# Three up-projection units run in two column parts, the first part while the last tile of tokens is normalised

## The chip, the cores and the metric

The kernel runs on the eight cores of one Trainium2 chip. Each core works alone on its own 344 tokens (342 that it keeps and one neighbour on either side); there is no traffic between cores. The metric is the device time of the slowest core in microseconds (us), the median of several executions. A core has five engines with instruction queues of their own: TensorE (PE in the profile, PEld for its weight loads), VectorE (DVE), ScalarE (ACT), GpSimd (POOL) and SyncE (SP), which here only issues DMA transfers. They meet through semaphores.

## The reference

An encoder block: a layer norm, a wide input projection, two mixers side by side (gated linear attention with 4 heads, neighbourhood attention with 8), the output projection, a residual with layer norm, a gated MLP with a three-token convolution, and a last residual with layer norm. Cut to the part around the change:

```python
mix = jnp.concatenate([o_gla, o_na], axis=-1) @ w_out[l]
x = layer_norm(DEEPNORM_ALPHA * x + mix, ln1_g[l], ln1_b[l])
f = conv_gated_mlp(x, w_up[l], conv_w[l], conv_b[l], w_down[l])
x = layer_norm(DEEPNORM_ALPHA * x + f, ln2_g[l], ln2_b[l])

def conv_gated_mlp(x, w_up, conv_w, conv_b, w_down):
    h = x @ w_up                                   # 1024 -> 5632
    zero = jnp.zeros_like(h[:, :1])
    h_prev = jnp.concatenate([zero, h[:, :-1]], axis=1)
    h_next = jnp.concatenate([h[:, 1:], zero], axis=1)
    h = h_prev * conv_w[0] + h * conv_w[1] + h_next * conv_w[2] + conv_b
    a, gate = jnp.split(h, 2, axis=-1)
    return (jax.nn.silu(gate) * a) @ w_down
```

## The kernel before

**Tiles and precision.** The 344 tokens of a core (M) are three tiles of 128, 128 and 88 rows (TILE; tile 2 is the short one). Every large product is made of three matmuls (three_pass, lines 110 to 112): each operand is held as a rounded high part and a low part, the remainder, and high times high, high times low and low times high add up in PSUM.

**Weights.** They come in units of 128x1024 numbers. SP loads unit n into one of three raw buffers (load_w, line 439) once the unit three places earlier has its low part. ACT copies the high part (split_hi, line 425), POOL subtracts to get the low part (split_lo, line 432), and the pair lies in one of four places of w_split until PE has used it. The eight units of the output projection are U_OUT to U_OUT+7 (the last four have places of their own in mid_r), the 44 up units begin at U_UP.

**The stretch of the change.** On PE: project(t, half, i) makes three matmuls of 512 columns for token tile t, output half and weight unit i (96 of them for tiles 0 and 1 with the attention heads first, then the rest). Twelve transposes (line 1774) turn the normalised output of the linear attention, head by head; ACT copies each head's high part (line 921), DVE makes its low part (line 1283), and the last four weight units need these. After the projections of all tiles, line 1791 turns the three tiles of the block's new input, x1, eight transposes per tile, each half when DVE has normalised it. Then the up units run one after the other, 24 matmuls of 344 columns each, tap by tap followed by the convolution on ACT and DVE.

On DVE, sum_and_normalise takes the tiles in order: the residual of either half (line 1294, which waits for that half's projection), the statistics (lines 973 and 978), centring and scaling (lines 1315 and 1320). After the third tile x1_lo_parts makes the low parts of all turned tiles (line 1330, six instructions), and line 1341 masks the first and last column. PE waits for all of that before the first up unit. On ACT, root computes the inverse deviation (lines 609 and 611) and line 935 copies the high part of each turned half.

Everything stands in each engine's queue in the order in which the code is written; there is no scheduler.

Of the kernel before, what the change touches and what calls it, by code (L numbers as in the profile page):

```python
# [17 lines left out]
ALU = mybir.AluOpType  # L18
ACT = mybir.ActivationFunctionType
# [4 lines left out]
P = 128  # L24
# [90 lines left out]
def encoder(nc, a, y_out):  # L115
    xln_own = nc.dram_tensor("xln_own", (M, D), F32).ap()
    with ExitStack() as ctx:
# [21 lines left out]
        kx_area = sb("kx_area", [P, 4640])  # L139
        qk_area = sb("qk_area", [P, 2 * GLA_H * M])  # L140
        with ExitStack() as sooner:
# [99 lines left out]
        assert at + 2 * KC * M <= BIG  # L241
        w_late = cut(mid_r, 0, KC - SLOTS, 2, D)

        x1 = cut(kx_area, 0, NTILE, D)
        x1t = cut(mid_r, 0, 2, KC, M)
        taps = cut(qk_area, 0, 4, OWN)
# [76 lines left out]
        def w_of(n):  # L323

            if n < NPAIR:
                return wk[:, n, 0, :], wk[:, n, 1, :]
            if U_OUT + SLOTS <= n < U_UP:
# [85 lines left out]
        def split_hi(act, n):  # L413
            if n >= NUNIT:
                return
            if n < NPAIR:
                act.wait_ge(wk_scaled, n + 1)
            act.wait_ge(raw_in[n % RAW], 16 * (n // RAW + 1))
            if U_OUT + SLOTS <= n < U_UP:
                for side in range(2):  # L420
                    act.wait_ge(pv_done[side], NP)
            else:
                prior = n - SLOTS if n < U_OUT + SLOTS or n >= U_UP + SLOTS else n - KC
                need(act, w_used, prior - NPAIR + 1)
            act.activation(w_of(n)[0], raw_of(n), ACT.Copy).then_inc(w_hi, 1)  # L425
# [10 lines left out]
        def _(sp):  # L436
# [167 lines left out]
        def _(act):  # L604
# [296 lines left out]

            for n in range(U_OUT + SLOTS, U_UP):
                split_hi(act, n)
# [20 lines left out]
            for n in range(U_UP, U_UP + SLOTS):  # L924
                split_hi(act, n)
            for t in range(NTILE - 1):
                root(NX + t, TILE[t])
            act.wait_ge(w_used, U_UP - NPAIR)
            for t in range(NTILE):
                if t == 1:  # L930
                    root(NX + NTILE - 1, TILE[NTILE - 1])
                for half in range(2):
                    act.wait_ge(x1_turned, 2 * t + half + 1)
                    src = ps[:, X1_BANK[t] + half, 0:4 * TILE[t]].rearrange("p (k n) -> p k n", k=4)
                    act.activation(x1t[:, 0, 4 * half:4 * half + 4, own_cols(t)], src, ACT.Copy).then_inc(x1_hi, 1)

# [34 lines left out]
        def _(dve):  # L971
# [325 lines left out]
            def sum_and_normalise(t, done, units, banks, added_by, k):  # L1297

                L, rows = NX + k * NTILE + t, TILE[t]
                i, tile = L % SRING, x1[0:rows, t, :]  # L1300
# [5 lines left out]
                if t < NTILE - 1:  # L1306
# [18 lines left out]
            def x1_lo_parts(t):  # L1325
                for half in range(2):
                    kcs = slice(4 * half, 4 * half + 4)
                    dve.wait_ge(x1_hi, 2 * t + half + 1)
                    src = ps[:, X1_BANK[t] + half, 0:4 * TILE[t]].rearrange("p (k n) -> p k n", k=4)
                    dve.tensor_tensor(x1t[:, 1, kcs, own_cols(t)], src, x1t[:, 0, kcs, own_cols(t)].bitcast(F32),  # L1330
                                      ALU.subtract).then_inc(x1_lo, 1)

            for t in range(NTILE):
                sum_and_normalise(t, mixed, U_UP, OUT_BANK, added, 0)
            for t in range(NTILE):
                x1_lo_parts(t)
# [15 lines left out]

            for col in (0, M - 1):
                some = ident[:, 0:2 * FC].rearrange("p (i f n) -> p i f n", i=2, n=1)
                dve.tensor_scalar(hid[:, :, :, col:col + 1], some, 0.0, None, ALU.mult).then_inc(set_done, 1)
            for fc in range(FC):
                convolve(2 * fc)
                convolve(2 * fc + 1)
# [13 lines left out]
        def _(pe):  # L1372
# [407 lines left out]
            for t in range(NTILE):  # L1780
                for half in range(2):
                    for i in range(SLOTS, KC):
                        project(t, half, i)

            for t in range(NTILE):
                rows = TILE[t]
# [7 lines left out]

            pe.wait_ge(masked, 2)
            for j in range(2 * FC):
# [195 lines left out]
```

## Time and profile before

| | us |
|---|---|
| median of 3 runs | 717.62 (716.71 to 717.79) |
| the profiled execution, its own time | 716.13 |
| span of its slowest core (core 1), first to last instruction | 714.0 |
| spans of the eight cores | 710.1 to 714.0 |
| PE busy in the span | 669.5 (94%) |
| DVE, ACT, POOL busy | 353.4, 334.1, 350.4 |

The span is 2.1 us shorter than the execution's own time, which is what lies before the first and after the last instruction. All times of the trace are those of core 1, counted from the start of its span. In a row of the order of time stand the start, the length, the engine, the line and operation, what is written and read, and in brackets the idle time of the engine before it and what ended that. A matmul's length contains its way through the array, so two in a row overlap; the cost of one in a run is the distance of their starts.

### The profile page before, as it was taken

The page shows a single profiled execution, that of the slowest core. Times are in us where ns is not written, and L with a number is a line of the kernel's source. Part 1 is how long each engine was busy: PE and PEld are TensorE (multiplying, and loading weights), DVE is VectorE, ACT ScalarE, POOL GpSimd, SP SyncE. Part 2 cuts the span into 40 slices and gives each one's busy share as a digit, 9 for nine tenths or more (in the row PEclk, how much of TensorE's full clock was granted, in tenths as well). Part 3 has the DMA queues.
Part 4 walks back from the last instruction along what each step waited for, and adds up shares of the span by engine and source line. Part 5 has one row for each costly group of instructions (what it writes and reads, how often), then busy time and mean ns, then how long its engine had stood idle before and what let it go on. Part 6 is the DMA issues. An engine that isn't in the chain of part 4 may idle for free.

```text
span 714.0 us, 9909 instructions; the slowest of 8 cores (710.1 to 714.0 us)
## 1 busy us (share of the span) xinstructions
PE 669.5 (94%) x3906; PEld 570.7 (80%) x3906; DVE 353.4 (49%) x573; ACT 334.1 (47%) x607; POOL 350.4 (49%) x163
## 2 busy tenths in 40 slices
PE   3999999989999999998989996999999999999995
PEld 2778877868878998775656775999999999877763
DVE  5777895693219200015883238366666666400018
ACT  3757767634262522137775232545555455422210
POOL 1356697747234634212004150477777777755640
PEclk9999999999999999996999998899999999999998
DMA  8943200523422213213741401444344443434302
GB/s 227 246 152 79 78 1 2 168 88 114 143 90 90 88 60 118 88 48 99 228 136 59 140 30 58 149 148 148 126 147 141 143 150 121 142 126 143 119 31 79
DMA packets 25264, 81.13 MB, mean 114 GB/s; under 512 B 3469, under 2 KB 4190, under 8 KB 25218
## 3 DMA queue, kind: packets, MB, share of 16 engines
q1 hardware_dynamic: 24886, 80.21, 35.5%
q8 instruction: 31, 0.51, 0.3%
q10 hardware_dynamic: 332, 0.29, 0.2%
q14 instruction: 15, 0.12, 0.1%
HBM read 76.27 MB, written 2.81 MB: 111 GB/s over the span
## 4 chain that ended last, share of the span: by engine, by line
PE 82%; DVE 8%; ACT 4%; issue 4%; DMA 1%; POOLq 0%; POOL 0%; DVEq 0%; SPq 0%; ACTq 0%
PE ps L110 24%; PE ps L112 23%; PE ps L111 23%; PE ps L1390 2%; DVE stats L973 2%; PE ps L1399 1%; PE ps L1400 1%; ACT big L864 1%; PE ps L1716 1%; PE ps L1649 1%; ACT big L873 1%; PE ps L1424 1%; PE ps L1721 1%; DMA big<-in_x_remote 1%; ACT big L882 1%
## 5 line engine op out<-in xcount | busy, mean ns | idle before, releaser
L432 POOL TENSOR_TENSOR w_split<-w_raw,w_split 128x1024 fp32r<-128x1024 f32 x94 | 229.8, 2449 | 193.6 <-ACT w_split L425 193.6
L425 ACT ACTIVATE w_split<-w_raw 128x1024 fp32r<-128x1024 f32 x94 | 99.1, 1054 | 108.0 <-PE ps L112 105.1
L110 PE MATMUL ps<-mid_r,w_split 128*128 128x344 f32 x352 | 113.7, 323 | 2.8 <-DVE mid_r L1341 2.8
L111 PE MATMUL ps<-mid_r,w_split 128*128 128x344 f32 x352 | 113.2, 322 | 0.0
L112 PE MATMUL ps<-mid_r,w_split 128*128 128x344 f32 x352 | 113.1, 321 | 0.0
L110 PE MATMUL ps<-w_split,big_r 128*128 128x512 f32 (+2 forms) x260 | 103.5, 398 | 2.1 <-POOL w_split L432 1.6
L112 PE MATMUL ps<-w_split,big_r 128*128 128x512 f32 (+2 forms) x260 | 102.4, 394 | 0.0
L111 PE MATMUL ps<-w_split,big_r 128*128 128x512 f32 (+2 forms) x260 | 102.3, 393 | 0.0
L110 PEld LDWEIGHTS ps<-mid_r,w_split 128*128 128x128 f32 x352 | 67.0, 190 | 3.1 <-DVE mid_r L1341 3.1
L111 PEld LDWEIGHTS ps<-mid_r,w_split 128*128 128x128 f32 x352 | 67.0, 190 | 0.0
L112 PEld LDWEIGHTS ps<-mid_r,w_split 128*128 128x128 f32 x352 | 67.0, 190 | 0.0
L110 PEld LDWEIGHTS ps<-w_split,big_r 128*128 128x128 f32 (+2 forms) x260 | 46.1, 177 | 16.7 <-POOL w_split L432 2.0
L112 PEld LDWEIGHTS ps<-w_split,big_r 128*128 128x128 f32 (+2 forms) x260 | 46.0, 177 | 14.4
L111 PEld LDWEIGHTS ps<-w_split,big_r 128*128 128x128 f32 (+2 forms) x260 | 46.1, 177 | 13.6
L1348 DVE SCALAR_TENSOR_TENSOR qk_area<-ps,conv,qk_area 128x342 f32<-128x342 f32 x44 | 25.2, 574 | 63.8 <-ACT qk_area L944 63.8
L1362 DVE TENSOR_TENSOR qk_area<-qk_area 128x342 f32<-128x342 f32 x22 | 54.4, 2471 | 2.4 <-DVE qk_area L1350 0.4
L1294 DVE SCALAR_TENSOR_TENSOR kx_area<-kx_area,ps 128x512 f32<-128x512 f32 (+1 forms) x12 | 8.2, 680 | 86.9 <-PE ps L112 86.7
L112 PE MATMUL ps<-big_r,w_split 128*128 128x344 f32 (+2 forms) x140 | 47.6, 340 | 0.0
L110 PE MATMUL ps<-big_r,w_split 128*128 128x344 f32 (+1 forms) x128 | 42.9, 335 | 0.0
L111 PE MATMUL ps<-big_r,w_split 128*128 128x344 f32 (+1 forms) x128 | 42.9, 335 | 0.0
L1178 DVE COPY mid<-ps 128x512 f32<-128x512 f32 x3 | 1.9, 683 | 80.9 <-PE ps L112 80.9
L432 POOL TENSOR_TENSOR mid_r<-w_raw,mid_r 128x1024 fp32r<-128x1024 f32 x5 | 11.7, 2354 | 60.5 <-ACT mid_r L425 60.5
(212 smaller groups left out, 1308.0 us busy)
## 6 DMA issues: line engine op xcount, KB each, us to landing
w_raw<-in_w_units SPq DMA_DIRECT2D x100, 512.0 KB, 3.3
big<-in_bias SPq DMA_DIRECT2D x24, 304.0 KB, 3.7
big<-in_x_remote SPq DMA_DIRECT2D x9, 448.0 KB
w_split_x<-in_x_window SPq DMA_DIRECT2D x6, 512.0 KB, 12.3
vg_area<-in_x_remote SPq DMA_DIRECT2D x6, 448.0 KB
qk_area<-vg_area SPq DMA_DIRECT2D x4, 344.0 KB, 5.2
gains<-in_ln_g SPq DMA_DIRECT2D x2, 512.0 KB, 5.8
gains<-in_ln_b SPq DMA_DIRECT2D x2, 512.0 KB, 7.0
```

What stands on the lines that cost most here:

```text
L110: pe.matmul(out, lh, rh, start=first, stop=False)
L111: pe.matmul(out, lh, rl, start=False, stop=False)
L112: return pe.matmul(out, ll, rh, start=False, stop=last)
L425: act.activation(w_of(n)[0], raw_of(n), ACT.Copy).then_inc(w_hi, 1)
L432: pool.tensor_tensor(lo, raw_of(n), hi.bitcast(F32), ALU.subtract).then_inc(w_lo, 1)
L864: act.activation(p_of, p_of, ACT.Exp, bias=nmax[0:rows, i:i + 1], scale=-1.0, accum_out=psum_p[0:rows, i:i + 1]).then_inc(p_done, 1)
L873: act.activation(pt[:, n % 4, 0:4, 0:rows], ps[:, 4 + n % 2, :].rearrange("p (k q) -> p k q", k=4)[:, :, 0:rows], ACT.Copy).then_inc(pt_ac ...
L973: dve.bn_stats(stats[0:rows, L % SRING, half, :], tile[:, half * HALF:(half + 1) * HALF]).then_inc(stat_done, 1)
L1294: dve.scalar_tensor_tensor(x1[0:rows, t, cols], x1[0:rows, t, cols], ALPHA, ps[0:rows, banks[t][half], :], ALU.mult, ALU.add).then_inc(add ...
L1348: dve.scalar_tensor_tensor(to, ps[:, j % 8, 0:OWN], conv[:, fc, part, 0:1], to, ALU.mult, ALU.add).then_inc(tap_prev, 1)
L1362: dve.tensor_tensor(prod[:, fc % 2, :], taps[:, 2 * fc % 4, :], taps[:, (2 * fc + 1) % 4, :], ALU.mult).then_inc(prod_done, 1)
L1390: mm = pe.transpose(ps[:, turn_bank(T) + half, k * rows:(k + 1) * rows], x_tile[T][0:rows, kc * P:(kc + 1) * P], ident[0:rows, 0:rows])
```

## The change

It edits one stretch, from the end of the linear attention to the first up units.

- **PE.** Two of the eight pieces of tile 2's projection move between the second and the third head's transposes. The rest of tiles 0 and 1 comes next, then tile 0 is turned, half of tile 2's projection follows, tile 1 is turned, and the projection of tile 2 ends. The first three up units (UP_EARLY) then run over columns 0 to 255 (tiles 0 and 1) alone, tile 2 is turned at the head of the third of them, and after that the same three run again over the last 88 columns.
- **Weights.** The last output unit and the first three up units get places in areas that are free by then (w_last in qk_area, w_first in big), so ACT splits all four right after the linear attention's norm, ahead of its copies of the turned heads. SP loads three more units ahead of the normalisation.
- **DVE.** The residual, statistics and scaling of tile 2 come after the low parts of tile 0 and around those of tile 1. The masks of the two end columns are made apart, one with each end's tile.
- **Places.** The high part of the turned tiles lies in vg_area, the low part at the end of mid; tile 2 is turned into PSUM banks 4 and 5, which its own projection has filled before. Setting the end columns of the hidden layer moves into the fifth pass of the convolution loop.

The diff, without the changes that only rename or move a definition:

```diff
-        w_late = cut(mid_r, 0, KC - SLOTS, 2, D)
+        w_late = cut(mid_r, 0, KC - SLOTS - 1, 2, D)
+        w_last = cut(qk_area_r, 0, 2, D)
+        w_first = [cut(big_r, i, 2, D) for i in (2560, 2560 + 2 * D, (FC + FC // 3) * M)]
...
-        x1t = cut(mid_r, 0, 2, KC, M)
+        x1t = [cut(vg_area_r, 0, KC, M), cut(mid_r, MID - KC * M, KC, M)]
...
-        X1_BANK = (6, 0, 2)
+        X1_BANK = (6, 0, 4)
+        UP_EARLY = 3
...
-            if U_OUT + SLOTS <= n < U_UP:
+            if U_UP - 1 <= n < U_UP + len(w_first):
+                act.wait_ge(o_done, GLA_H)
+            elif U_OUT + SLOTS <= n < U_UP:
                 for side in range(2):
                     act.wait_ge(pv_done[side], NP)
             else:
-                prior = n - SLOTS if n < U_OUT + SLOTS or n >= U_UP + SLOTS else n - KC
+                prior = n - SLOTS if n < U_OUT + SLOTS or n >= U_UP + len(w_first) + SLOTS else n - KC
+                if U_UP + SLOTS <= n < U_UP + len(w_first) + SLOTS:
+                    prior = n - KC - SLOTS
...
-            load_w(U_UP + RAW)
+            for n in range(U_UP + RAW, U_UP + 2 * RAW):
+                load_w(n)
             sp.wait_ge(normed, 2 * NTILE)
             load_gains(a["ln2_g"], a["ln2_b"])
-            for n in range(U_UP + RAW + 1, NUNIT):
+            for n in range(U_UP + 2 * RAW, NUNIT):
...
+            for n in range(U_UP - 1, U_UP + len(w_first)):
+                split_hi(act, n)
...
+            root(NX, TILE[0])
+            turn_x1_hi(0)
+            root(NX + 1, TILE[1])
+            turn_x1_hi(1)
+            root(NX + 2, TILE[2])
+            turn_x1_hi(2)
+            split_hi(act, U_UP + len(w_first))
...
+            def mask_end(i, col):
+                for part in x1t:
+                    ends = part[:, :, col:col + 1]
+                    ins = dve.tensor_scalar(ends, ends.bitcast(F32), edges[:, i:i + 1], None, ALU.mult)
+                ins.then_inc(masked, 1)
+
+            sum_and_normalise(0, mixed, U_UP, OUT_BANK, added, 0)
+            sum_and_normalise(1, mixed, U_UP, OUT_BANK, added, 0)
+            x1_lo_parts(0)
+            dve.wait_ge(x1_lo, 2)
+            mask_end(0, 0)
+            residual(2, 0, mixed, U_UP, OUT_BANK, added)
+            x1_lo_parts(1)
+            residual(2, 1, mixed, U_UP, OUT_BANK, added)
+            normalise(2, added, 0)
+            x1_lo_parts(2)
             dve.wait_ge(x1_lo, 2 * NTILE)
-            for i, col in enumerate((0, M - 1)):
-                ends = x1t[:, :, :, col:col + 1]
-                dve.tensor_scalar(ends, ends.bitcast(F32), edges[:, i:i + 1], None, ALU.mult).then_inc(masked, 1)
+            mask_end(1, M - 1)
...
+                if h == 2:
+                    project(2, 0, 0)
+                    project(2, 0, 1)
...
-            for i in range(SLOTS):
-                for half in range(2):
-                    project(2, half, i)
-            pe.wait_ge(o_lo, GLA_H)
-            for t in range(NTILE):
...
+            def project_rest(t, half):
+                for i in range(SLOTS, KC):
+                    project(t, half, i)
...
+            project(2, 0, 2)
+            project(2, 0, 3)
+            pe.wait_ge(o_lo, GLA_H)
+            for t in range(2):
+                for half in range(2):
+                    project_rest(t, half)
+            turn_x1(0)
+            for i in range(SLOTS):
+                project(2, 1, i)
+            project_rest(2, 0)
+            turn_x1(1)
+            project_rest(2, 1)
+
+            def up(j, cols):
                 w = unit(U_UP + j)
                 need(pe, tap_done, j - 7)
                 for kc in range(KC):
-                    mm = three_pass(pe, ps[:, j % 8, 0:M], by_kc(w, kc), pair_of(x1t, kc), kc == 0, kc == KC - 1)
-                mm.then_inc(w_used, 1)
+                    if (j, kc, cols) == (UP_EARLY - 1, 0, early):
+                        turn_x1(2)
+                    mm = three_pass(pe, ps[:, j % 8, cols], by_kc(w, kc), tuple(part[:, kc, cols] for part in x1t), kc == 0, kc == KC - 1)
+                return mm
+
+            early, late = slice(0, 2 * P), slice(2 * P, M)
+            pe.wait_ge(x1_lo, 4)
+            pe.wait_ge(masked, 1)
+            for j in range(UP_EARLY):
+                up(j, early)
+            pe.wait_ge(x1_lo, 6)
+            pe.wait_ge(masked, 2)
+            for j in range(UP_EARLY):
+                up(j, late).then_inc(w_used, 1)
+            for j in range(UP_EARLY, 2 * FC):
+                up(j, slice(0, M)).then_inc(w_used, 1)
```

Three places show how the instructions stand; ps is PSUM, a shape is that of what is written.

PE before, from the last projection matmul to the first up unit (kx_area is x1, w_split the weights, mid_r the turned x1; line 1791 turns):

```order
L112 MATMUL ps<-mid_r,big_r 88x512
L1791 MATMUL ps<-ident,kx_area 128x128 x16
L1791 MATMUL ps<-ident,kx_area 128x88 x8
L110 MATMUL ps<-mid_r,w_split 128x344
L111 MATMUL ps<-mid_r,w_split 128x344
L112 MATMUL ps<-mid_r,w_split 128x344
```

Here all three tiles are turned in one piece, ahead of every up matmul.

PE now, at the second and third up unit (line 1823 turns; vg_area_r and mid_r hold the turned x1, big_r the weights):

```order
L112 MATMUL ps<-vg_area_r,big_r 128x256
L1823 MATMUL ps<-ident,kx_area 128x88 x8
L110 MATMUL ps<-vg_area_r,big_r 128x256
L111 MATMUL ps<-mid_r,big_r 128x256
L112 MATMUL ps<-vg_area_r,big_r 128x256
```

The turning of tile 2 moved between two up matmuls of 256 columns; 72 matmuls of 88 columns follow later for the same three units.

ACT before, after the attention's norm (line 918), at the copies of the turned heads (line 921):

```order
L914 ACTIVATE rms_inv<-ss,rms_eps 88x4
L918 ACTIVATE rms_inv<-rms_inv 128x4 x2
L918 ACTIVATE rms_inv<-rms_inv 88x4
L921 ACTIVATE big_r<-ps 128x344 x4
L425 ACTIVATE w_split<-w_raw 128x1024 x4
L609 ACTIVATE logv<-agg,eps 128x1
L611 ACTIVATE rstd<-logv 128x1
```

The copies of the heads come first here, the weight splits behind them.

ACT now (lines 933 and 938 are those two):

```order
L929 ACTIVATE rms_inv<-ss,rms_eps 88x4
L933 ACTIVATE rms_inv<-rms_inv 128x4 x2
L933 ACTIVATE rms_inv<-rms_inv 88x4
L439 ACTIVATE qk_area_r<-w_raw 128x1024
L439 ACTIVATE big_r<-w_raw 128x1024 x3
L938 ACTIVATE big_r<-ps 128x344 x4
L624 ACTIVATE logv<-agg,eps 128x1
L626 ACTIVATE rstd<-logv 128x1
L945 ACTIVATE vg_area_r<-ps 128x4x128 x2
```

Three of the four up-unit splits moved ahead of the heads' copies, behind that of the last output unit, which stood ahead of the norm before.

DVE before, at the end of tile 2's normalisation (line 1320 scales, 1330 makes low parts, 1341 masks):

```order
L973 BN_STATS stats<-kx_area 88x6
L978 BN_AGGR agg<-stats 88x2
L1315 SCALAR_TENSOR_TENSOR kx_area<-kx_area,agg,gains 88x512 x2
L1320 SCALAR_TENSOR_TENSOR kx_area<-kx_area,rstd,gains 88x512 x2
L1330 TENSOR_TENSOR mid_r<-ps,mid_r 128x4x128 x4
L1330 TENSOR_TENSOR mid_r<-ps,mid_r 128x4x88 x2
L1341 TENSOR_SCALAR mid_r<-mid_r,edges 128x16 x2
```

All low parts and both masks stand at the very end here.

DVE now, behind the scaling of tile 1 (line 1344):

```order
L1344 SCALAR_TENSOR_TENSOR kx_area<-kx_area,rstd,gains 128x512 x2
L1354 TENSOR_TENSOR mid_r<-ps,vg_area_r 128x4x128 x2
L1360 TENSOR_SCALAR vg_area_r<-vg_area_r,edges 128x8
L1360 TENSOR_SCALAR mid_r<-mid_r,edges 128x8
L1312 SCALAR_TENSOR_TENSOR kx_area<-kx_area,ps 88x512
L1354 TENSOR_TENSOR mid_r<-ps,vg_area_r 128x4x128 x2
L1312 SCALAR_TENSOR_TENSOR kx_area<-kx_area,ps 88x512
```

The low parts of tiles 0 and 1 and the first mask moved ahead of tile 2's statistics, and the residual of tile 2 stands around those of tile 1.

## Rows read from the trace of the kernel before

**Rows 1.** The stretch in windows: us, busy by engine, PEclk, DMA share, GB/s

```profile
430.00:434.00 4.00, 4.00 (x19) 2.66 (x18) 3.93 (x7) 0.50 (x2) 0.00 (x0) 1.00 0.00 0
...
437.30:439.90 2.60, 0.00 (x1) 0.01 (x1) 2.53 (x6) 1.46 (x4) 0.00 (x0) 0.96 0.00 0
...
446.00:448.00 2.00, 2.00 (x9) 2.00 (x8) 0.00 (x0) 0.00 (x0) 0.00 (x0) 0.50 0.93 264
...
450.70:455.00 4.30, 4.30 (x29) 4.30 (x29) 1.15 (x2) 3.71 (x5) 2.40 (x1) 1.00 0.08 30
```

**Rows 2.** PE in order of time: start us, length us, engine, line, operation

```profile
410.74 0.76 PE L1774 MATMUL ps<-ident,big 128*128 128x128 f32 x6
412.30 0.94 PE L1774 MATMUL ps<-ident,big 128*128 128x128 f32 x6 [0.80 <-DVE big_r L1283]
...
418.66 0.39 PE L110 MATMUL ps<-mid_r,big_r 128*128 128x512 f32 x1
...
435.34 1.91 PE L1791 MATMUL ps<-ident,kx_area 128*128 128x128 f32 x16
439.90 1.51 PE L1791 MATMUL ps<-ident,kx_area 88*128 88x88 f32 x8 [2.65 <-DVE kx_area L1320]
444.25 0.65 PE L110 MATMUL ps<-mid_r,w_split 128*128 128x344 f32 x1 [2.84 <-DVE mid_r L1341]
...
450.69 0.32 PE L110 MATMUL ps<-mid_r,w_split 128*128 128x344 f32 x1
...
458.20 0.32 PE L110 MATMUL ps<-mid_r,w_split 128*128 128x344 f32 x1
```

**Rows 3.** DVE in order of time, from the first residual to the masks

```profile
421.74 0.69 DVE L1294 SCALAR_TENSOR_TENSOR kx_area<-kx_area,ps 128x512 f32<-128x512 f32 x1 [7.46 <-PE ps L112]
424.41 0.69 DVE L1294 SCALAR_TENSOR_TENSOR kx_area<-kx_area,ps 128x512 f32<-128x512 f32 x1 [1.98 <-PE ps L112]
...
429.23 1.43 DVE L1294 SCALAR_TENSOR_TENSOR kx_area<-kx_area,ps 128x512 f32<-128x512 f32 x2
...
434.79 0.68 DVE L1294 SCALAR_TENSOR_TENSOR kx_area<-kx_area,ps 88x512 f32<-88x512 f32 x1
...
440.43 3.34 DVE L1330 TENSOR_TENSOR mid_r<-ps,mid_r 128x512 fp32r<-128x512 f32 x6
443.80 0.39 DVE L1341 TENSOR_SCALAR mid_r<-mid_r,edges 128x16 fp32r<-128x16 f32 x2
```

**Rows 4.** PE, matmuls of 128 columns in the linear attention, in order of time

```profile
182.96 0.28 PE L112 MATMUL ps<-w_split,mid_r 128*128 128x128 f32 x1
...
185.31 0.28 PE L112 MATMUL ps<-w_split,mid_r 128*128 128x128 f32 x1
```

**Rows 5.** Windows over stretches of narrow matmuls alone, columns as in rows 1

```profile
182.80:185.40 2.60, 2.60 (x25) 2.60 (x24) 0.00 (x0) 0.00 (x0) 0.00 (x0) 1.00 0.91 359
390.00:395.00 5.00, 5.00 (x42) 3.59 (x42) 1.07 (x4) 1.06 (x1) 4.72 (x3) 1.00 0.65 238
```

**Rows 6.** ACT and SP (the queue that issues loads), in order of time

```profile
399.56 1.29 SPq L519 DMA_DIRECT2D kx_area<-xln_own  x3
...
403.47 0.40 ACT L918 ACTIVATE rms_inv<-rms_inv 128x4 f32<-128x4 f32 x3
411.23 0.81 ACT L921 ACTIVATE big_r<-ps 128x344 fp32r<-128x344 f32 x2 [7.37 <-PE ps L1774]
...
418.30 0.35 SPq L439 DMA_DIRECT2D w_raw<-in_w_units  x1
...
421.50 1.06 ACT L425 ACTIVATE w_split<-w_raw 128x1024 fp32r<-128x1024 f32 x1 [2.91 <-DMA w_raw<-in_w_units]
```

**Rows 7.** ACT and POOL in the loop over the up units, in order of time

```profile
450.89 0.64 ACT L944 ACTIVATE qk_area<-ps,conv 128x342 f32<-128x342 f32 x1 [8.98 <-PE ps L112]
...
461.16 2.40 POOL L432 TENSOR_TENSOR w_split<-w_raw,w_split 128x1024 fp32r<-128x1024 f32 x1 [0.69 <-ACT w_split L425]
...
469.69 0.64 ACT L944 ACTIVATE qk_area<-ps,conv 128x342 f32<-128x342 f32 x1 [0.29 <-PE ps L112]
```

More of the change, by code:

```diff
@@ L139, in encoder @@
         kx_area = sb("kx_area", [P, 4640])
-        qk_area = sb("qk_area", [P, 2 * GLA_H * M])
+        with ExitStack() as sooner:
+            qk_area = sooner.enter_context(nc.sbuf_tensor("qk_area", [P, 2 * GLA_H * M], F32))
+        qk_area_r = sb("qk_area_r", [P, 2 * GLA_H * M], F32R)
         with ExitStack() as sooner:
@@ L326, in w_of @@
                 return wk[:, n, 0, :], wk[:, n, 1, :]
+            if n == U_UP - 1:
+                return w_last[:, 0, :], w_last[:, 1, :]
+            if U_UP <= n < U_UP + len(w_first):
+                return w_first[n - U_UP][:, 0, :], w_first[n - U_UP][:, 1, :]
             if U_OUT + SLOTS <= n < U_UP:
@@ L900, in _ @@
                     attended_hi(m - 2)
-            for n in range(U_OUT + SLOTS, U_UP):
+            for n in range(U_OUT + SLOTS, U_UP - 1):
                 split_hi(act, n)
@@ L921, in _, with turn_x1_hi @@
                 act.activation(mix[:, 0, h, :], ps[:, OT_BANK[h], 0:M], ACT.Copy).then_inc(o_hi, 1)
[L924 to L928, printed above, removed]
-            for t in range(NTILE):
-                if t == 1:
-                    root(NX + NTILE - 1, TILE[NTILE - 1])
+            def turn_x1_hi(t):
                 for half in range(2):
@@ L934, in _ @@
                     src = ps[:, X1_BANK[t] + half, 0:4 * TILE[t]].rearrange("p (k n) -> p k n", k=4)
-                    act.activation(x1t[:, 0, 4 * half:4 * half + 4, own_cols(t)], src, ACT.Copy).then_inc(x1_hi, 1)
+                    act.activation(x1t[0][:, 4 * half:4 * half + 4, own_cols(t)], src, ACT.Copy).then_inc(x1_hi, 1)
+            root(NX, TILE[0])
[5 more added lines that the diff above has]
+            split_hi(act, U_UP + len(w_first))
             def tap(j):
@@ L1299, in sum_and_normalise @@
                 L, rows = NX + k * NTILE + t, TILE[t]
-                i, tile = L % SRING, x1[0:rows, t, :]
+                tile = x1[0:rows, t, :]
                 for half in range(2):
@@ L1305, in sum_and_normalise, with normalise @@
                         measure_half(L, tile, rows, half)
-                if t < NTILE - 1:
+                normalise(t, added_by, k, measured_already=t == NTILE - 1)
+            def normalise(t, added_by, k, measured_already=False):
+                L, rows = NX + k * NTILE + t, TILE[t]
+                i, tile = L % SRING, x1[0:rows, t, :]
+                if not measured_already:
                     for half in range(2):
@@ L1329, in x1_lo_parts @@
                     src = ps[:, X1_BANK[t] + half, 0:4 * TILE[t]].rearrange("p (k n) -> p k n", k=4)
-                    dve.tensor_tensor(x1t[:, 1, kcs, own_cols(t)], src, x1t[:, 0, kcs, own_cols(t)].bitcast(F32),
+                    dve.tensor_tensor(x1t[1][:, kcs, own_cols(t)], src, x1t[0][:, kcs, own_cols(t)].bitcast(F32),
                                       ALU.subtract).then_inc(x1_lo, 1)
[L1333 to L1336, printed above, removed]
+            def mask_end(i, col):
[13 more added lines that the diff above has]
+            x1_lo_parts(2)
             dve.wait_ge(x1_lo, 2 * NTILE)
-            for i, col in enumerate((0, M - 1)):
-                ends = x1t[:, :, :, col:col + 1]
-                dve.tensor_scalar(ends, ends.bitcast(F32), edges[:, i:i + 1], None, ALU.mult).then_inc(masked, 1)
+            mask_end(1, M - 1)
             def convolve(j):
@@ L1350, in convolve @@
                 dve.scalar_tensor_tensor(to, ps[:, j % 8, 2:M], conv[:, fc, part, 2:3], to, ALU.mult, ALU.add).then_inc(tap_done, 1)
-            for col in (0, M - 1):
-                some = ident[:, 0:2 * FC].rearrange("p (i f n) -> p i f n", i=2, n=1)
-                dve.tensor_scalar(hid[:, :, :, col:col + 1], some, 0.0, None, ALU.mult).then_inc(set_done, 1)
             for fc in range(FC):
+                if fc == 4:
+                    for col in (0, M - 1):
+                        some = ident[:, 0:2 * FC].rearrange("p (i f n) -> p i f n", i=2, n=1)
+                        dve.tensor_scalar(hid[:, :, :, col:col + 1], some, 0.0, None, ALU.mult).then_inc(set_done, 1)
                 convolve(2 * fc)
@@ L1775, in _, with turn_x1 @@
                 mm.then_inc(o_turned, 1)
-            for i in range(SLOTS):
-                for half in range(2):
-                    project(2, half, i)
-            pe.wait_ge(o_lo, GLA_H)
[L1780 to L1785, printed above, removed]
+            def project_rest(t, half):
+                for i in range(SLOTS, KC):
+                    project(t, half, i)
+            def turn_x1(t):
                 rows = TILE[t]
@@ L1793, in _ @@
                     mm.then_inc(x1_turned, 1)
-            pe.wait_ge(masked, 2)
-            for j in range(2 * FC):
+            project(2, 0, 2)
[11 more added lines that the diff above has]
+            def up(j, cols):
                 w = unit(U_UP + j)
```

1 line of the change is left out of this document (added).

## The prediction, made before the changed kernel ran

> **What bounds the kernel now.** I began with the busy shares by engine: PE is busy for 94% of the span, so only a stretch in which PE stands still, runs slowly or does needless work can pay. The stretch between output projection and up projection is such a place. The windows show it [rows 1]: from 430 to 434 PE is full and DVE nearly so, from 437.3 to 439.9 PE does nothing while DVE works, from 446 to 448 PE is full but its granted clock is 0.50, and from 450.7 it is 1.00 again. So the projection ends, PE waits for DVE, loses its clock, and begins the up units at half of it.
>
> PE in order of time gives the sizes [rows 2]. After 16 transposes at 435.34 it waits 2.65 us, does the eight transposes of tile 2, waits 2.84 us, and starts the first up unit at 444.25. DVE's order tells why [rows 3]: from 424.41 it has no gap until the masks at 443.80, and the last projection matmul (435.34) is long past by then. The chain that PE waits for is DVE's own queue: three tiles of 4.8 to 5.6 us each, six low parts of 3.34 us, and the masks.
>
> **What the change removes, by steps.** (1) The two waits, 2.65 + 2.84 = 5.49 us [rows 2]. (2) The first up unit at half clock: 444.25 to 450.69 is 6.44 us for 24 matmuls; the next two units take 458.20 - 450.69 = 7.51 us for 48, so 0.1565 us a matmul and 3.76 a unit. That is 2.68 us [rows 2]. (3) The eight transposes of tile 2 at half clock take 1.51 us; at full clock 16 take 1.91, so 0.119 each and 0.95 for eight: 0.56 us [rows 2]. (4) The 0.80 us that PE waits between the second and the third head's transposes [rows 2] is filled with six projection matmuls; 72 of them take 435.34 - 418.66 = 16.68 us, so 0.232 each and 1.39 for six. I take 0.70, as the copies before it come a little later (below). Together 9.43 us.
>
> **What it adds.** Three units now take 144 matmuls, 72 of 256 columns and 72 of 88, in place of 72 of 344. Neither width stands in the trace, so both are bounded by neighbours. 344 columns cost 0.1565 and 512 cost 0.232 [rows 2]; 168 columns more are 0.075 more, and that line gives about 0.118 at 256. But 128 columns do not cost the 0.060 of that line: 21 starts from 182.96 to 185.31 are 0.112 apart [rows 4], so there is a floor, which I put down to the new 128-column weight that each loads: PEld is busy for all 2.60 us of that stretch [rows 5]. For 256 columns the price lies between 0.112 and 0.1565, and I take 0.118, from the line that the two wider rows make. For 88 columns it lies between 0.077 (88/128 of 0.112, were the cost by columns after all) and 0.112, and I take 0.112, as a floor doesn't fall with the width. The sum is 72 x (0.118 + 0.112 - 0.1565) = 5.29 us more work on PE; with the low ends 72 x (0.112 + 0.077 - 0.1565) = 2.34, with the high ends 72 x 0.112 = 8.06.
>
> The Trainium skill, TensorE: Matmul & The Clock Gate, section Back-to-back issue gap, says for single matmuls at full clock that one of N columns follows the last after N/2.4 + 2.5 ns, 56 ns at 128. This trace doesn't agree: 112 ns at 128 [rows 4]. By that rule as an estimate the added work would be 72 x (0.109 + 0.039 - 0.1565), some 0.6 us less than nothing, and the time 707.5; it is the far end of the first rival below.
>
> **Does the cover hold?** I walk PE's new order with durations of before. Head transposes start at 410.74. ACT now splits four weights ahead of the heads' copies: it is free at 403.87 and needs 1.06 us each for the first three at most [rows 6], until about 406.9. The fourth (the third up unit) needs its raw buffer, which comes free when POOL has the low part of the first: 404.9 + 2.40 [rows 7] is 407.3; a load reaches ACT 421.50 - 418.30 = 3.2 us after its issue [rows 6], so the split runs from 410.5 to 411.6. The first head's copy starts then and not at 411.23: 0.4 late, and the third head's transposes, 412.30 before, can start at 412.7 [rows 2, 6]. PE is there at 411.5 + 1.39 = 412.9, so nothing is lost. The x1 loads stand behind that weight load in SP's queue, so they go out at 407.7 in place of 399.56 [rows 6]; the first residual needs them at about 418, which leaves 10 us. POOL's low parts run from 404.9 to 414.5, with nothing else queued there.
>
> PE has done twelve transposes and twelve matmuls at 415.1 (before: 418.66 - 2.78 = 415.9) and tiles 0 and 1 (48 matmuls, 11.1 us) at 426.2. Tile 0 is normalised at 415.1 + 5.75 + 4.82 = 425.7 (first numbers: 424.41 - 418.66 and 429.23 - 424.41 [rows 2, 3]), so its transposes wait for nothing, with 0.5 us to spare. They and 24 matmuls of tile 2 last until 432.7. Tile 1 is normalised 4.9 us after its second residual (434.79 - 429.23 less one residual, 0.67 [rows 3]), at 431.4: 1.3 to spare. Then 0.95 of transposes and 2.78 of matmuls end at 436.5, and the low parts of tile 1 are due near 435.3.
>
> Now the main cover. Tile 2's last residual can start at 436.8, and it takes 4.82 as tile 0 did: normalised at 441.6. PE runs two early units meanwhile, 48 x 0.118 = 5.7, until 442.1, then turns tile 2 until 443.1 and runs the third until 445.9. Copy, low part and mask end near 444.7. The late part lasts 72 x 0.112 = 8.06, and the fourth up unit starts at 453.9, where it started at 458.20 [rows 2]: 4.3 us earlier. The step sum gives 9.43 - 5.29 = 4.14; I take 4.2.
>
> **Does the gain last?** Downstream PE sets the pace. The seventh up unit has its low part at 463.56 [rows 7] and is needed at 458.20 + 3 x 3.76 = 469.5, 5.9 us later. Its split stands behind the first tap on ACT, which waits for the first unit: 445.9 + 2.7 = 448.6, 2.3 earlier than 450.89 [rows 7]. Need moves 4.2, supply 2.3, and 4.0 us of lead are left. Taps still wait 0.29 us for PE each two units [rows 7], so ACT and DVE can catch up. Setting the hidden layer's end columns, two short DVE instructions like the masks (0.39 us for two [rows 3]), falls into that slack. SP's gains for the last norm are issued a microsecond later, ahead of 60 loads, each needed much later.
>
> **The rivals.** *Narrow is cheaper than a floor:* 88 columns at 0.077 and 256 at 0.112 save 2.9 us more: 710.5. For it: nothing so narrow in this form was timed; against it: the floor at 128 [rows 4]. *Narrow costs more, or a cover is late:* if 256 columns cost what 344 do, 2.8 us of the gain go: 716.2. A late tile would do the same: the margins are only 0.5 us in two places. *The early split is in the way:* ACT waits for one load ahead of the heads' copies. If that load takes 7 us and not 3.2, the copies come 4.2 late, PE waits 416.5 - 412.9 = 3.6 us before the third head, and the time is 717.0, no change. Against it: the load has the queue to itself. *Slower:* the clock. If the granted clock falls at the start of the 72 matmuls of 88 columns, each costs twice 0.112, 8.06 us more in all, and the time is 721.5. It decides from 4.2/0.112 = 38 of the 72 at half clock. Against it: the clock stayed 1.00 over 24 matmuls of 128 columns and over narrow ones from 390 to 395 [rows 5]; it fell only after PE had stood still [rows 1].
>
> **How the numbers follow.** The profiled execution took 716.13 itself, 1.5 under the median of 717.62; the step sum makes 711.9 of it and 713.4 of the median. Chances: forecast 0.60, cheaper 0.08, dearer or late 0.14, early split in the way 0.08, slower clock 0.10. About 0.2% (1.4 us) can be told from no change. Faster by more holds the forecast, the cheaper case and most of the dearer one, 0.78; within 0.2% 0.12; slower 0.10. The range, 710.5 to 716.6, takes in both bounds of the widths, and leaves out the last two cases and the page's far end.
>
> **What would show it.** In the profile after: no PE wait over 0.5 us from 411 to 455 and PEclk 1.00 throughout; starts 0.118 apart at 256 columns and 0.112 at 88; the fourth up unit 4.2 us earlier than 458.20; POOL's split of the third up unit done before the heads are turned. Wrong it would be if the waits for line 1283's low parts grow, if PE waits for the mask of the last column, or if the up loop begins to wait for weights.

## The result: slower, and the profile after

The changed kernel took 721.75 us in the median (four runs, 721.15 to 722.37), beside 717.31 (716.71 to 717.79) for the kernel before, timed beside it: a ratio of 1.0060, with an interval of 1.0046 to 1.0075. The forecast was 713.4 and a range that ended at 716.6, so even the sign was wrong. The profiled execution took 721.15 itself; its slowest core is again core 1, with a span of 719.0 where it was 714.0. In the runs on two further chips that are told below, some executions fell into a slower state that meets any kernel; the medians given for e1 to e8 hold them, the ratios do not, and only ratios are compared.

The waits come first. Before, PE had three of them between 395 and 470 us, those of [rows 2]. This is the view of waits of PE in the same stretch after (engine, what it was to write, line, and who ended the wait: us in total, times, longest):

```profile
PE ps L1811 <- DVE big_r L1301: 1.5, 1, 1.5
```

Both long waits are gone, on all eight cores, as intended. The wait before the third head's transposes is not filled but longer on this core, 1.5 us for 0.8; so it is on cores 2, 5 and 6 (1.4 to 1.7), while the other four cores have none any more. That costs something, but not 5 us of span.

The order of time on PE answers to [rows 2]: start, length, engine, line and operation.

```profile
409.90 0.76 PE L1811 MATMUL ps<-ident,big 128*128 128x128 f32 x6
...
413.58 0.94 PE L1811 MATMUL ps<-ident,big 128*128 128x128 f32 x6 [1.53 <-DVE big_r L1301]
...
415.75 0.39 PE L110 MATMUL ps<-mid_r,big_r 128*128 128x512 f32 x1
...
426.86 1.03 PE L1823 MATMUL ps<-ident,kx_area 128*128 128x128 f32 x8
...
433.27 1.04 PE L1823 MATMUL ps<-ident,kx_area 128*128 128x128 f32 x8
...
443.38 0.28 PE L111 MATMUL ps<-mid_r,big_r 128*128 128x256 f32 x1
...
445.87 0.28 PE L111 MATMUL ps<-mid_r,big_r 128*128 128x256 f32 x1
...
446.15 0.28 PE L111 MATMUL ps<-mid_r,big_r 128*128 128x88 f32 x1
...
449.15 0.29 PE L111 MATMUL ps<-mid_r,big_r 128*128 128x88 f32 x1
...
449.40 0.42 PE L110 MATMUL ps<-vg_area_r,big_r 128*128 128x88 f32 x1
...
458.15 0.42 PE L112 MATMUL ps<-vg_area_r,big_r 128*128 128x88 f32 x1
458.36 0.63 PE L110 MATMUL ps<-vg_area_r,w_split 128*128 128x344 f32 x1
...
464.32 0.32 PE L110 MATMUL ps<-vg_area_r,w_split 128*128 128x344 f32 x1
```

The prices of both widths came as forecast: 21 starts lie between 443.38 and 445.87, so 0.119 us a matmul at 256 columns, and 27 between 446.15 and 449.15, so 0.111 at 88. But from 449.40 to 458.15 there are 41 starts, 0.213 apart. From the 31st of the 72 narrow matmuls on, each costs nearly twice its price. The fourth up unit starts at 458.36, not at 453.9 as forecast, and is slow itself: 5.96 us up to 464.32, where 3.76 is a unit's price.

The windows show why (us, then busy time and instructions of PE, PEld, DVE, ACT and POOL, the granted clock of TensorE, where 1.00 is 2.4 GHz and 0.50 is 1.2, DMA share, GB/s; after, core 1):

```profile
446.00:448.00 2.00, 2.00 (x21) 2.00 (x19) 0.00 (x0) 0.00 (x0) 1.33 (x1) 1.00 0.19 76
448.00:450.00 2.00, 2.00 (x17) 2.00 (x17) 0.41 (x1) 1.08 (x2) 0.00 (x0) 0.84 0.80 262
450.00:452.00 2.00, 2.00 (x12) 2.00 (x11) 0.73 (x2) 1.97 (x3) 1.43 (x1) 0.50 0.00 0
...
460.00:462.00 2.00, 2.00 (x9) 2.00 (x8) 0.46 (x1) 0.68 (x2) 1.74 (x1) 0.50 0.06 23
462.00:464.00 2.00, 2.00 (x11) 2.00 (x10) 0.00 (x0) 0.00 (x0) 0.62 (x1) 0.75 0.21 33
464.00:466.00 2.00, 2.00 (x15) 2.00 (x14) 0.77 (x2) 1.48 (x2) 0.00 (x0) 1.00 0.60 229
...
476.00:480.00 4.00, 4.00 (x24) 4.00 (x24) 1.66 (x3) 2.46 (x4) 2.34 (x3) 0.81 0.48 150
```

The half clock that the change took away from the first up unit came back in the narrow pass: 1.00 at its start, 0.50 from 450, and 1.00 again from about 463, within the fourth up unit, of 344 columns. PE and PEld are shown busy for the whole of every window, so the busy shares say nothing of it. All eight cores show the fall in this pass, though not at the same matmul: on core 1 it leaves 42 of the 72 at half clock, on the others 13 to 40, and the time is that of the slowest core. A second loss follows: on core 1 the clock stands at 0.81 from about 473 to 488 us.

A third loss shows in the starts of single up units further on, first after, then before:

```profile
471.88 0.32 PE L110 MATMUL ps<-vg_area_r,w_split 128*128 128x344 f32 x1
...
488.63 0.32 PE L110 MATMUL ps<-vg_area_r,w_split 128*128 128x344 f32 x1
...
526.43 0.32 PE L110 MATMUL ps<-vg_area_r,w_split 128*128 128x344 f32 x1
```

```profile
495.81 0.32 PE L110 MATMUL ps<-mid_r,w_split 128*128 128x344 f32 x1
```

Ten units at full clock take 526.43 - 488.63 = 37.80 us after and 495.81 - 458.20 = 37.61 before [rows 2], so a unit costs 3.78 where it cost 3.76, on every core. Over the 41 units from the fourth on that is 0.8 us. The four units from 471.88 to 488.63, which hold the stretch at 0.81, take 16.75, which is 1.6 more than four at 3.78.

The balance on core 1 closes with these. The fourth up unit starts 0.16 us later than before (458.36 less 458.20), it takes 2.2 more than its price (5.96 - 3.78), the stretch at 0.81 costs 1.6, the dearer units 0.8, and 0.2 comes behind the up units (102.04 us from the last up matmul to the end, 101.82 before). Together 5.0, and the span grew by 5.0.

### The profile page after: what moved, and what is told of

The parts are those of the page before. It is cut to its first block, busy times and chain, and to the rows that moved or that the text cites. A ratio compares the mean times of both kernels' runs of the same rounds, so it can differ in the third digit from the quotient of the medians.

```text
span 719.0 us, 10056 instructions; the slowest of 8 cores (711.0 to 719.0 us)
## 1 busy us (share of the span) xinstructions
PE 677.2 (94%) x3978; PEld 579.8 (81%) x3978; DVE 354.1 (49%) x575; ACT 333.3 (46%) x607; POOL 350.1 (49%) x163
## 4 chain that ended last, share of the span: by engine, by line
PE 81%; DVE 6%; ACT 6%; issue 4%; DMA 2%; POOL 1%; POOLq 0%; DVEq 0%; SPq 0%; ACTq 0%
PE ps L110 23%; PE ps L112 23%; PE ps L111 23%; PE ps L1424 2%; PE ps L1433 1%; DVE stats L991 1%; PE ps L1434 1%; ACT big L879 1%; DMA big<-in_x_remote 1%; PE ps L1750 1%; ACT big L888 1%; ACT big L897 1%; PE ps L1458 1%; PE ps L1755 1%; DMA w_raw<-in_w_units 1%
## 5 line engine op out<-in xcount | busy, mean ns | idle before, releaser
L446 POOL TENSOR_TENSOR w_split<-w_raw,w_split 128x1024 fp32r<-128x1024 f32 x91 | 222.3, 2445 | 185.3 <-ACT w_split L439 185.3
L439 ACT ACTIVATE w_split<-w_raw 128x1024 fp32r<-128x1024 f32 x91 | 95.8, 1053 | 103.5 <-PE ps L112 103.5
L110 PE MATMUL ps<-vg_area_r,w_split 128*128 128x344 f32 x328 | 106.9, 326 | 0.0
L112 PE MATMUL ps<-vg_area_r,w_split 128*128 128x344 f32 x328 | 106.4, 324 | 0.0
L111 PE MATMUL ps<-mid_r,w_split 128*128 128x344 f32 x328 | 106.4, 324 | 0.0
L110 PEld LDWEIGHTS ps<-vg_area_r,w_split 128*128 128x128 f32 x328 | 63.4, 193 | 0.0
L111 PEld LDWEIGHTS ps<-mid_r,w_split 128*128 128x128 f32 x328 | 63.3, 193 | 0.0
L112 PEld LDWEIGHTS ps<-vg_area_r,w_split 128*128 128x128 f32 x328 | 63.3, 193 | 0.0
L971 ACT ACTIVATE big_r<-qk_area 128x342 fp32r<-128x342 f32 x22 | 10.8, 491 | 63.3 <-DVE qk_area L1396 63.3
```

The costliest lines, as they stand in the source:

```text
L110: pe.matmul(out, lh, rh, start=first, stop=False)
L111: pe.matmul(out, lh, rl, start=False, stop=False)
L112: return pe.matmul(out, ll, rh, start=False, stop=last)
L446: pool.tensor_tensor(lo, raw_of(n), hi.bitcast(F32), ALU.subtract).then_inc(w_lo, 1)
L971: act.activation(hid[:, 0, fc, 1:M - 1], prod[:, fc % 2, :], ACT.Copy).then_inc(hid_hi, 1)
```

## The experiments

The first theory, T1, is that the second pass loses the clock because its matmuls are 88 columns wide: long rows of them, with no wait in between, are not enough to hold it. Its rivals seek the cause in what else is new in this stretch (the turned tile in other banks, weights and operands read from other areas), or in the head of the stretch, where loads and copies now collide. Runs e1 to e4 were made on one further chip and e5 to e8 on another, so each ratio is to runs of the kernel before on the same chip. The changed kernel itself ran on the first chip (1.0060) and, as e5, on the last (1.0049).

### e1: the late pass 216 columns wide

```diff
-            early, late = slice(0, 2 * P), slice(2 * P, M)
+            early, late = slice(0, 2 * P), slice(P, M)
```

The second pass computes tile 1's columns once more, with the same numbers, beside those of tile 2; the places, the weights and the order stay.

> Edit: the second pass of the three up units covers columns 128 to 343 in place of 256 to 343, so 72 matmuls of 216 columns stand where 72 of 88 stood; tile 1 is computed twice, nothing is left out. Theory (the granted clock fell because of the 72 matmuls of 88 columns): the clock stays 1.00 from 436 us until the up loop; starts stay 0.112 us apart, since 216 columns stream in less than that; the 42 half-speed narrow matmuls (4.3 us on the profiled core), the 15 half-speed wide ones (2.0) and perhaps the 0.81 stretch after them (up to 2.7) go: 721.75 becomes 713 to 716. Rival A (the clock falls because tile 2 is turned among the up matmuls, or because weights come from other areas): nothing that it names is changed, 721 to 723 with the clock at 0.50 as before. Rival B (the late weight load ahead of the heads' copies is the cause): also 721 to 723.

Measured: 714.52 us, ratio 0.9987 (0.9976 to 0.9997). Of its profile, first PE in order of time, two matmuls of the second pass:

```profile
446.99 0.28 PE L111 MATMUL ps<-mid_r,big_r 128*128 128x216 f32 x1
...
452.35 0.27 PE L111 MATMUL ps<-mid_r,big_r 128*128 128x216 f32 x1
```

then windows over and behind that pass:

```profile
448.00:450.00 2.00, 2.00 (x20) 2.00 (x19) 0.00 (x0) 0.24 (x1) 0.14 (x1) 1.00 0.20 43
450.00:452.00 2.00, 2.00 (x20) 2.00 (x19) 1.15 (x2) 1.98 (x3) 0.57 (x1) 1.00 0.64 229
...
458.00:460.00 2.00, 2.00 (x15) 2.00 (x14) 1.15 (x2) 1.70 (x3) 1.25 (x2) 1.00 0.77 262
```

From 446.99 to 452.35 there are 48 starts, 0.112 apart: 216 columns cost what 88 cost at full clock. And the clock stays at 1.00, on all eight cores from 436 to 500 us. With two and a half times as much work in the pass the kernel is faster than with the narrow one. Since bank, areas and order are those of the changed kernel, the rivals that blame them fall; so does the one that blames the head, where PE still waits 1.4 us on this profile's slowest core.

### e2: x1 loaded ahead of the third up unit's weights

```diff
-            for n in range(U_OUT + SLOTS + RAW, U_UP + RAW):
+            for n in range(U_OUT + SLOTS + RAW, U_UP + RAW - 1):
...
-            for n in range(U_UP + RAW, U_UP + 2 * RAW):
+            for n in range(U_UP + RAW - 1, U_UP + 2 * RAW):
```

It tests the second miss, the wait before the third head. In the changed kernel the load for which ACT's third split waits goes out and the three loads of x1 follow at once, in the order of time of SP and ACT:

```profile
406.51 0.33 SPq L453 DMA_DIRECT2D w_raw<-in_w_units  x1
406.93 2.57 SPq L533 DMA_DIRECT2D kx_area<-xln_own  x3
...
411.57 1.06 ACT L439 ACTIVATE big_r<-w_raw 128x1024 fp32r<-128x1024 f32 x1 [5.70 <-DMA w_raw<-in_w_units]
412.54 0.79 ACT L938 ACTIVATE big_r<-ps 128x344 fp32r<-128x344 f32 x2
```

The load takes 411.57 - 406.51 = 5.1 us to reach ACT, where [rows 6] gave 3.2, and the heads' copies stand behind it. That holds for the four cores that wait, where the load takes 5.0 to 5.2; on the four that do not wait it takes 3.3 to 3.7, though the loads of x1 follow there too, and why the cores differ is not shown. In e2 the x1 loads are issued while that raw buffer is not yet free.

> Edit: SP issues the three x1 loads ahead of the load of the third up unit, not behind it. Nothing is left out. Theory (clock): the load of the third up unit then has the DMA engines to itself and takes some 3.2 us, not 5.1, so the wait before the third head's transposes falls from 1.5 to 0.3 us; the clock still falls in the 88-column pass; 721.75 becomes 720 to 721. Rival B (that load is the cause): 717 to 718, all of the loss goes.

Measured: 716.84, ratio 1.0018 (1.0008 to 1.0028). The wait before the third head is 0.2 us on its slowest core, 0.8 at most on any (core 1), and gone on five:

```profile
PE ps L1811 <- DVE big_r L1301: 0.2, 1, 0.2
```

The clock still falls:

```profile
448.00:450.00 2.00, 2.00 (x15) 2.00 (x15) 1.15 (x2) 1.98 (x3) 0.91 (x1) 0.70 0.27 107
450.00:452.00 2.00, 2.00 (x12) 2.00 (x11) 0.18 (x1) 1.65 (x4) 1.45 (x1) 0.50 0.03 8
...
458.00:460.00 2.00, 2.00 (x12) 2.00 (x11) 0.12 (x1) 0.49 (x1) 2.00 (x1) 0.74 0.00 0
```

So the two misses are separate. On the scale of the first chip the time is 1.0018 x 717.31 = 718.6, lower than the 720 to 721 that I expected; no stretch at 0.81 follows on this chip.

### e3: both

The edits of e1 and e2 together.

> Edit: both of the last two, the second pass over columns 128 to 343 and the x1 loads first. Nothing is left out. Theory (clock): the two gains add, 712 to 715, faster than the kernel before (717.3) by the 4 us that were predicted for the change, give or take one; no wait of PE over 0.5 us from 410 to 450. Rivals A and B: A gives 720 to 721, B 717 to 718.

Measured: 711.94, ratio 0.9947 (0.9932 to 0.9963), with the clock at 1.00 throughout the stretch. The ratio makes it 3.8 us (2.6 to 4.9) faster than the kernel before, where the prediction promised 4.2. In its profile (slowest core, the fourth up unit and the last up matmul) the stretch that was changed gains 4.4:

```profile
451.87 0.33 PE L110 MATMUL ps<-vg_area_r,w_split 128*128 128x344 f32 x1
...
606.72 0.32 PE L112 MATMUL ps<-vg_area_r,w_split 128*128 128x344 f32 x1
```

Its heads are turned from 408.82 on, so it takes 43.05 us to the fourth up unit, and before took 458.20 - 410.74 = 47.46 [rows 2]. The dearer units give 0.8 of that back. Since e3 is e2 with the wider pass and nothing else, the fall of the clock costs 1.0018 - 0.9947 = 0.0071 of some 716, 5.1 us on this chip.

### e4: no early pass

```diff
-        UP_EARLY = 3
+        UP_EARLY = 0
...
             early, late = slice(0, 2 * P), slice(2 * P, M)
+            turn_x1(2)
```

The other moves stay (early splits, interleaved normalisation, projection pieces); tile 2 is turned at once, and every up unit is 344 columns wide.

> Edit: the three units run in one pass over all 344 columns as before the change; tile 2 is turned ahead of them. The rest of the change stays. Nothing is left out. Theory (clock): no 88-column matmuls, but PE now waits for tile 2 for some 4 us and again for its mask, so the clock falls there as in the kernel before, and comes back in the first up unit; about 718 to 719.5, a little over the kernel before for the 1.5 us wait at the heads, clearly under 721.75. Rival A (the other parts of the change lower the clock): the clock is at 0.50 past the first up unit also here, 721 or more.

Measured: 719.14, ratio 1.0039 (1.0026 to 1.0052). Its waits of PE from 395 to 470 us:

```profile
PE ps L1823 <- DVE kx_area L1344: 4.3, 1, 4.3
PE ps L110 <- DVE mid_r L1360: 1.7, 1, 1.7
PE ps L1811 <- DVE big_r L1301: 1.2, 1, 1.2
```

Without up units to fill it, the gap for tile 2 is back in other shares: 6.0 us in two waits where [rows 2] had 5.49. The clock falls to 0.50 behind it, as it did before. The early pass is therefore what brings the gain, and the rest of the change alone loses. Part of that loss is the dearer unit: here too the 41 units from the fourth on take 0.8 us more than before, so the passes are not what makes them dearer. The high part of the turned tiles is now read from another area; whether that is the reason was not tried.

### e5: the changed kernel again, on the second further chip

> The changed kernel as it is, on the same chip as the three runs beside it and timed against the same runs of the kernel before. Nothing is left out. Theory (clock): the granted clock falls to 0.50 in the 88-column pass on all cores, for 10 to 14 us, with a loss of 5 to 7 us; the stretch at 0.81 that followed in the first profile may or may not stand here, and the ratio to before is 1.003 to 1.006. If the 0.81 stretch is absent here, as it was in the four runs above, the part of the loss above 1.003 is put down to it.

Measured: 719.89, ratio 1.0049 (1.0032 to 1.0065). The narrow pass falls to half clock on all cores here too; no stretch at 0.81 follows. The slowdown is the kernel's and not one chip's.

### e6 and e7: the same passes far from the change

Both are e3 with one edit in the middle of the up units, where nothing else of the change lies; e6 has the narrow second pass there, e7 the wide one (late, which is slice(P, M), in place of slice(2 * P, M) in the innermost line):

```diff
             for j in range(UP_EARLY, 2 * FC):
-                up(j, slice(0, M)).then_inc(w_used, 1)
+                if j in (20, 21, 22):
+                    up(j, early)
+                    if j == 22:
+                        for i in (20, 21, 22):
+                            up(i, slice(2 * P, M)).then_inc(w_used, 1)
+                else:
+                    up(j, slice(0, M)).then_inc(w_used, 1)
```

> Edit, on the kernel with the 216-column second pass and the x1 loads first (711.94): up units 20, 21 and 22, in the middle of the up loop, also run in two passes, all three over columns 0 to 255, then all three over columns 256 to 343. No tile is turned there and weights come from the usual places; nothing is left out. Theory (72 matmuls of 88 columns in a row lower the clock wherever they stand): 5.3 us of added work, and the clock goes to 0.50 for some 10 us, 4.9 us more (what lay between the two kernels that differ in the second pass's width alone): 721 to 723. Rival A (the place lowers the clock, with its turned tile or its weights): the work alone, 717 to 718, clock 1.00.

> Edit: as the last, but the second pass of units 20, 21 and 22 covers columns 128 to 343 (216 columns). Nothing is left out. Theory (clock): the same number of matmuls at the same distance of 0.112 us, so 5.3 us of added work and the clock at 1.00 throughout: 716.5 to 718. Rival A gives the same for both kernels. If splitting costs more than the distance of starts says (weights late in the loop, for one), this kernel shows it: over 718 with the clock at 1.00.

Measured: e6 721.15, ratio 1.0070 (1.0057 to 1.0084); e7 717.55, ratio 1.0021 (1.0011 to 1.0032). The windows of e6 in that place:

```profile
524.00:528.00 4.00, 4.00 (x38) 4.00 (x36) 0.00 (x0) 0.00 (x0) 0.09 (x1) 1.00 0.21 79
528.00:532.00 4.00, 4.00 (x39) 4.00 (x38) 1.15 (x2) 2.10 (x4) 1.04 (x1) 1.00 0.00 0
532.00:536.00 4.00, 4.00 (x24) 4.00 (x23) 3.23 (x3) 1.56 (x2) 3.69 (x2) 0.57 0.39 114
536.00:540.00 4.00, 4.00 (x17) 4.00 (x18) 1.51 (x3) 2.45 (x4) 2.35 (x2) 0.58 0.41 149
```

and of e7:

```profile
528.00:532.00 4.00, 4.00 (x38) 4.00 (x37) 1.15 (x2) 2.21 (x4) 1.15 (x1) 1.00 0.00 0
532.00:536.00 4.00, 4.00 (x34) 4.00 (x33) 3.33 (x3) 1.46 (x2) 3.67 (x2) 1.00 0.33 121
```

The narrow pass loses the clock here as well, with no wait of PE, no transposes and other weights around it; the wide one keeps it. That is T1 by itself. Two prices follow. The clock of the narrow pass costs 1.0070 - 1.0021 = 0.0049 of some 717, 3.5 us. And the work that two passes add, at full clock, stands in the trace. These are the starts of the fourth up unit and of the last up matmul in e7, on its slowest core:

```profile
453.50 0.33 PE L110 MATMUL ps<-vg_area_r,w_split 128*128 128x344 f32 x1
...
613.59 0.32 PE L112 MATMUL ps<-vg_area_r,w_split 128*128 128x344 f32 x1
```

Between them lie 160.09 us, and 606.72 - 451.87 = 154.85 in e3, whose units there are whole. The difference is 5.24 us, beside the prediction's term of 5.29.

### e8: the third split behind the heads' copies

```diff
-            for n in range(U_UP - 1, U_UP + len(w_first)):
+            for n in range(U_UP - 1, U_UP + len(w_first) - 1):
...
+            split_hi(act, U_UP + len(w_first) - 1)
```

This is e3 with ACT's third up-unit split placed behind its copies of the turned heads.

> Edit, on the kernel of 711.94: ACT splits the third up unit behind its copies of the turned heads, not ahead of them. Nothing is left out. Theory: the wait of 0.3 us before the third head's transposes goes, and with it at most that much: 711.5 to 712, not to be told from 711.94. Rival B (ACT's early splits still cost more than the waits show): 711 or less.

Measured: 711.73, ratio 0.9937 (0.9923 to 0.9952). No core waits before the third head any more, but what e2's order had left of that wait was short, and the time cannot be told from e3's. Either is faster than both kernels.

## Why the prediction was wrong, step by step

**The step that failed** is the rival *Slower: the clock*, and what I set against it: that the clock had stayed at 1.00 over 24 matmuls of 128 columns and over narrow ones from 390 to 395 [rows 5], and "fell only after PE had stood still". Those two stretches were no stand-in for 72 matmuls of 88 columns: the first is 2.6 us long and wider, the second mixed. In this pass the clock fell with PE standing still nowhere near it (its last wait ended at 413.58, over 30 us earlier), on every core, and e6 shows the same with other work around it. The rival had the mechanism, the price (721.5; measured 721.75) and the point from which it decides (38 of 72 at half clock; measured 42 on the slowest core), but a chance of only 0.10. Its place was a little off: it put the fall at the first narrow matmul and ended it with the last. Measured, 30 ran at full clock, and the half clock outlasted the pass by most of the fourth up unit: 42 x (0.213 - 0.111) = 4.3 us in the pass, and 2.2 behind it. That is 6.5 for the rival's 8.06; that its total came out so near is partly chance, as the head's miss, the stretch at 0.81 and the dearer units (below) made up the rest.

Of the forecast for the profiled execution, 711.9, the measured 721.15 is 9.25 over: 4.5 by the start of the fourth up unit (458.36 for 453.9), 2.2 in it, 1.6 at 0.81, 0.8 in the dearer units, 0.2 behind them.

The Trainium skill, TensorE: Matmul & The Clock Gate, section HAM oscillation — how this bites in real kernels, tells of thin matmuls whose clock falls in the waits between short stretches of work. Here the clock fell without a wait, which the trace decides: PE is shown busy for all of the windows in which it fell.

**The waits removed**, 5.49 us: right. Neither stands in the profile after, and e4 shows that the early up units are what fills them.

**The half clock removed**, 2.68 and 0.56 us: right for the place, wrong for the sum, since as much came back further on. Where the wide pass keeps the clock (e1, e3) it did not come back in this stretch.

**The head gap**, a gain of 0.70: right on four cores, wrong on the other four, and the slowest is one of these. There it became a longer wait, 1.53 us, through the rival *the early split is in the way*, against which I had written that "the load has the queue to itself". Its load took 5.1 us with the loads of x1 behind it, between my 3.2 and the rival's 7; e2, with those loads ahead, has 0.8 us of wait at most. By the fourth up unit this costs about 1.0 us of the forecast (the 88-column pass began at 446.11 where 445.9 was forecast, from a start 0.84 earlier: 409.90 for 410.74).

**The added work**, 5.29 us: right. 0.119 and 0.111 were measured for 0.118 and 0.112, and e7 gives 5.24 for the whole.

**The cover.** The walk along the three tiles held. DVE in order of time, after, answers to [rows 3]:

```profile
425.00 1.41 DVE L1344 SCALAR_TENSOR_TENSOR kx_area<-kx_area,rstd,gains 128x512 f32<-128x512 f32 x2
...
430.56 1.41 DVE L1344 SCALAR_TENSOR_TENSOR kx_area<-kx_area,rstd,gains 128x512 f32<-128x512 f32 x2
...
437.12 0.68 DVE L1312 SCALAR_TENSOR_TENSOR kx_area<-kx_area,ps 88x512 f32<-88x512 f32 x1 [1.29 <-PE ps L112]
...
440.61 1.41 DVE L1344 SCALAR_TENSOR_TENSOR kx_area<-kx_area,rstd,gains 88x512 f32<-88x512 f32 x2
...
444.75 0.23 DVE L1360 TENSOR_SCALAR mid_r<-mid_r,edges 128x8 fp32r<-128x8 f32 x1
```

Tile 0 is scaled at 426.41 (425.00 + 1.41) and PE turns it from 426.86; tile 1 is scaled at 431.97 and turned from 433.27, by the rows of PE above: margins of 0.45 and 1.30 where 0.5 and 1.3 were forecast. Tile 2 is scaled at 442.02 (441.6) and masked at 444.98 (444.7), and PE waited for none of them.

**Does the gain last?** Not whole, where there is one. Taps and weights kept up: PE waits for neither among the up units. But the prediction took the price of a whole unit as unchanged, 3.76, without a reason, and it came out at 3.78 in the profile of the changed kernel and in those of e1 to e8: 0.8 us.

## What to carry to other kernels

Splitting a product into column passes to fill a wait may pay for the wait with the clock: ask of the narrow pass not only what it costs at full clock but whether a long row of such matmuls is anywhere in the trace at 1.00, and give the slow case a real chance where none is. Where narrower matmuls are no cheaper (here 88, 128 and 216 columns all cost about 0.11 us), widen the pass by columns that are computed already: it was free here and held the clock. Compare the price of units that a change leaves alone, too: 0.02 us on each of 41 was 0.8. And a load that an engine is to meet ahead of its urgent work must be timed with the loads that are issued right behind it.

## What the hardware showed unexpectedly

- A row of 72 matmuls without a wait in it lost the clock, from 1.00 to 0.50 (2.4 to 1.2 GHz), where they were 88 columns wide (after, e2, e5, e6), and kept it at 216 columns (e1, e3, e7, e8), with the same 0.11 us from start to start at full clock and the same full busy time of PE and PEld in the windows. What in the narrower ones makes the difference the records don't show, and no width between the two was tried.
- On the first chip a stretch at 0.81 came some microseconds after the return to full clock, on all eight cores of the changed kernel and on six of the kernel before; in the profiles from the two further chips there was none. It cost core 1 some 1.6 us. The Trainium skill, TensorE: Matmul & The Clock Gate, Part 1, names a limit on the current that takes a die to 13/16 of its clock when three of its cores run dense matmuls; the level agrees with the 0.81 here, but here the stretch ended, at 488 us on core 1, while the same matmuls ran on at 1.00. Whether it is that was not tried, nor why the chips differ.
- The order of two loads on SP seems to move the time by more than the wait that it shortened: by the ratios e3 is 2.9 us faster than e1, and the wait before the third head was 1.4 us on e1's slowest core and 0.3 on e3's. In the two profiles the stretch from the first head's transposes to the fourth up unit differs by no more than that wait (44.16 us in e1, 43.05 in e3); the rest lies ahead of it, as PE comes to those transposes at 410.77 in e1 and at 408.82 in e3. The slowest cores of e6, e7 and e8, all with e3's order of loads, come there at 410.93, 410.54 and 410.66, which speaks for chance in the profiled execution of e3; for the executions without a profile it is not shown.
